# Squared keys in two float32r parts, and two modulation pairs summed by TensorE in column groups

**Profile.** How to read it: one execution, slowest core, us unless ns; L and a number is a source line. 1 busy time by engine, 2 the same in 40 slices (tenths; PEclk the granted TensorE clock), 3 DMA queues, 4 the chain that set the end, 5 groups by cost and what they waited for, 6 DMA issues and landing times.

```text
span 566.2 us, 9551 instructions; the slowest of 8 cores (561.8 to 566.2 us)
## 1 busy us (share of the span) xinstructions
PE 551.0 (97%) x3740; PEld 470.3 (83%) x3740; DVE 376.1 (66%) x933; ACT 222.5 (39%) x366; POOL 65.3 (12%) x122
## 2 busy tenths in 40 slices
PE   8888999999999999999999999999999999999996
PEld 6466778887888887777877888999999999999884
DVE  5699957898795739688684986763033176555783
ACT  3655624531251125344245342323212354333761
POOL 1000000001031100500111101210100013222200
PEclk9898999999999999999999999999999999999999
DMA  7997152723347451634452137776799799999781
GB/s 210 314 328 269 52 172 75 265 71 116 131 110 224 121 187 65 179 114 142 156 160 63 33 113 224 254 223 222 224 298 322 251 317 324 327 326 328 277 292 38
DMA packets 33215, 112.07 MB, mean 198 GB/s; under 512 B 3857, under 2 KB 6609, under 8 KB 32786
## 3 DMA queue, kind: packets, MB, share of 16 engines
q1 hardware_dynamic: 24562, 87.27, 47.2%
q0 software_dynamic: 6848, 22.71, 13.0%
q10 hardware_dynamic: 1760, 1.47, 1.1%
HBM read 107.36 MB, written 2.90 MB: 195 GB/s over the span
## 4 chain that ended last, share of the span: by engine, by line
PE 90%; ACT 3%; DVE 3%; DMA 2%; issue 1%; SPq 0%; DVEq 0%; ACTq 0%
PE pB L701 24%; PE pA L746 12%; PE pB L746 10%; PE pA L701 8%; PE pX L1177 5%; PE pY L746 4%; DMA xT<-in_x 2%; PE pB L760 2%; PE pA L760 2%; PE pY L701 2%; PE pX L701 2%; PE pY L1032 1%; PE pX L1054 1%; PE pX L1002 1%; PE pA L833 1%; PE pY L1074 1%
## 5 line engine op out<-in xcount | busy, mean ns | idle before, releaser
L701 PE MATMUL pB<-h_hi,w_lo 128*128 128x512 f32 x208 | 63.6, 393 | 0.0
L701 PE MATMUL pB<-h_hi,w_hi 128*128 128x512 f32 x176 | 59.6, 419 | 4.0 <-ACT h_hi L1240 3.0
L701 PE MATMUL pB<-h_lo,w_hi 128*128 128x512 f32 x176 | 55.5, 396 | 0.0
L1664 DVE CUSTOM_DVE_ANT_0 ada_ring<-ada_ring,c_bc 128x1024 f32<-128x1024 f32 x34 | 40.2, 1217 | 11.2 <-DMA ada_ring<-in_ada 10.8
L701 PEld LDWEIGHTS pB<-h_hi,w_lo 128*128 128x128 f32 x208 | 39.0, 188 | 8.5
L701 PEld LDWEIGHTS pB<-h_hi,w_hi 128*128 128x128 f32 x176 | 30.6, 188 | 13.9 <-issue 5.1
L701 PEld LDWEIGHTS pB<-h_lo,w_hi 128*128 128x128 f32 x176 | 32.4, 188 | 9.9 <-issue 2.5
L746 PE MATMUL pA<-h_q,w_raw 128*128 128x130 f32 x320 | 39.9, 277 | 0.1
L746 PEld LDWEIGHTS pA<-h_q,w_raw 128*128 128x128 f32 x320 | 37.5, 190 | 2.1 <-issue 1.6
L637 POOL DMA_DIRECT2D ada_ring<-in_ada x16 | 11.6, 723 | 171.0 <-DVE mod_raw L1664 132.1
L746 PE MATMUL pB<-h_q,w_raw 128*128 128x130 f32 x224 | 28.0, 278 | 0.2 <-ACT g_vT L1296 0.2
(11 more groups left out here) (471 smaller groups left out, 1161.8 us busy)
## 6 DMA issues: line engine op xcount, KB each, us to landing
w_raw<-in_w_in SPq DMA_DIRECT2D x52, 512.0 KB, 4.7
w_raw<-in_w_up SPq DMA_DIRECT2D x44, 512.0 KB, 7.4
ada_ring<-in_ada POOLq DMA_DIRECT2D x16, 1024.0 KB, 5.8
down_raw<-in_w_down SPq DMA_DIRECT2D x22, 512.0 KB, 7.8
ada_place<-in_ada SPq DMA_DIRECT2D x6, 1024.0 KB, 23.4
w_raw<-in_w_branch SPq DMA_DIRECT2D x12, 512.0 KB, 5.6
w_raw<-in_w_out SPq DMA_DIRECT2D x8, 512.0 KB, 6.8
xT<-in_x SPq DMA_DIRECT2D x3, 1024.0 KB, 10.7
```

Of the source, the lines that this page charges most:

```text
L701: ins = mm(dst[:, hf * HALF:(hf + 1) * HALF], w[:, k, :], h[:, k, hf * HALF:(hf + 1) * HALF], start=start, stop=stop)
L1664: return v.tensor_tensor_reduce(out=tile, in0=tile, in1=c_bc[:], scale=1.0, scalar=0.0, op0=MUL, op1=ADD, accum_out=mod_raw[:, n:n + 1])
```

**Timings so far.**

| what | before |
|---|---|
| median of 3 runs (their times) | 567.94 us (599.93, 567.43, 567.94) |
| the profiled execution: time, span of its slowest core | 568.0 us, 566.2 us |
| spans of all cores | 561.8 to 566.2 us |
| TensorE busy | 551.0 us, 97% of the span |
| VectorE busy | 376.1 us, 66% |
| ScalarE busy | 222.5 us, 39% |
| modulation rows on VectorE (`ada_ring<-ada_ring,c_bc`, 34 of them) | 40.2 us, mean 1217 ns |
| DMA, mean over the span | 198 GB/s |

**Computes.**

```python
c_act = jax.nn.silu(c)
mod = (c_act @ ada_w[l] + ada_b[l])[:, None, :]          # 1024 x 6144 weights
sh1, sc1, gt1, sh2, sc2, gt2 = jnp.split(mod, 6, axis=-1)
h = rms_norm(x, norm1_g[l]) * (1.0 + sc1) + sh1
proj = h @ w_in[l]                                        # all three mixers and the gates
...
k = rms_norm(k.reshape(Bn, S, DIFF_HEADS, 2, DIFF_DH), k_g)   # mean of k*k over 64 channels
...
x = x + gt1 * (merged @ w_out[l])
h = rms_norm(x, norm2_g[l]) * (1.0 + sc2) + sh2
x = x + gt2 * conv_gated_mlp(h, ...)
```

**Modification.**

`k_sums` multiplies two float32r parts in place of one float32 array: ScalarE writes the square of the keys a second time, rounded to float32r (`d_sqh`), VectorE subtracts that from the full square (`d_sql`, in `key_squares`), and TensorE adds the products of both parts. For heads 0 and 2 `k_sums` moves from step 4 to step 5 of the value window. VectorE's pairs of modulation rows move behind the maxima of the scores in the heads. In the opening, the modulation of tiles 1 and 2 is summed by TensorE: a silu of `c`, repeated over 32 columns (`c_rep`), is the stationary side, the weights stream past it in four column groups, ScalarE copies the result to `mod_rows`, and two products with a column of ones bring it onto the partitions. The weights of these tiles come in another layout (`ada_t`), and `keep_clock` has 8 products for 14.

```diff
@@ -311,6 +313,8 @@
     n_rstd = st.new("n_rstd", [P, T])
     c_row = st.new("c_row", [1, D])
     lr_w = st.new("lr_w", [P, KD, LR_COLS])
+    c_rep = st.new("c_rep", [P, KD, LR_COLS])
+    mod_rows = st.new("mod_rows", [P, len(MOD_PE), 2 * P])
     squares = [x_sq[:, k] for k in range(4)] + [n_full[:, 0], n_full[:, 1], x_sq[:, 0], x_sq[:, 1]]
     lr_raw = st.new("lr_raw", [P, KD, GLA_LR])
     sc_b1 = st.new("sc_b1", [P, KD])
@@ -360,8 +364,10 @@
     d_wT = df.new("d_wT", [P, 8, NQ])
     d_v = df.new("d_v", [P, 8, P])
     d_sq = nc.alloc_sbuf_tensor_at("d_sq", [P, T], F32, offset=BASE + df.at)
+    d_sql = nc.alloc_sbuf_tensor_at("d_sql", [P, T], F32R, offset=BASE + df.at)
     df.at += 4 * T
     d_var = nc.alloc_sbuf_tensor_at("d_var", [P, T], F32, offset=BASE + df.at)
+    d_sqh = nc.alloc_sbuf_tensor_at("d_sqh", [P, T], F32R, offset=BASE + df.at)
     d_rs = nc.alloc_sbuf_tensor_at("d_rs", [P, T], F32, offset=BASE + df.at + 4 * T)
     d_s = df.new("d_s", [P, 2, T])
     d_qs = df.new("d_qs", [P, 3, NQ])
@@ -546,6 +552,8 @@
             if k == 0:
                 for n in range(2):
                     sp.dma_start(ada_first[0][:, n], ada_pairs[0][:, n]).then_inc(s(f"row_loaded{KD * n}"), 16)
+            elif k in MOD_PE:
+                sp.dma_start(ada_first[k], a["ada_t"][k - 1]).then_inc(s(f"row_loaded{k}"), 16)
             else:
                 sp.dma_start(ada_first[k], ada_pairs[k]).then_inc(s(f"row_loaded{k}"), 16)
             if k == 0:
@@ -930,6 +938,24 @@
             return {first: lambda: inner(no), first + 2: lambda: gla_out(no), first + 4: lambda: gla_sums(no)}
 
 
+        def modulation_sums(k):
+
+            pe.wait_ge(s("cols_ready"), 2)
+            pe.wait_ge(s(f"row_loaded{k}"), 16)
+            for kd in range(KD):
+                c, r0 = kd % 4, LR_GROUPS[kd % 4]
+                ins = mm(pA[r0:r0 + LR_COLS, HALF:HALF + 2 * P], c_rep[:, kd, :], ada_first[k][:, kd // 4, 2 * P * c:2 * P * (c + 1)],
+                         start=(kd < 4), stop=(kd >= 4))
+            ins.then_inc(s("mod_summed"), 1)
+
+        def modulation_turn(k):
+
+            pe.wait_ge(s("mod_rows"), k)
+            for n in range(2):
+                ins = mm(pA[:, HALF + 2 * P + 2 * k + n:HALF + 2 * P + 2 * k + n + 1], mod_rows[:, k - 1, P * n:P * (n + 1)], ones[:, 0:1],
+                         start=True, stop=True)
+            ins.then_inc(s("mod_turned"), 1)
+
         def low_rank(k):
 
             pe.wait_ge(s("nrm_full"), k + 1)
@@ -956,15 +982,23 @@
                 with_hi(name, k)
             if k > 1:
                 split_products(LAGGED, k - 1)
+            if k == 1:
+                modulation_sums(2)
             low_rank(k)
+            if k == 0:
+                modulation_sums(1)
+            elif k == 1:
+                modulation_turn(2)
             pe.wait_ge(s("h_ready"), k + 1)
             for name in STARTUP:
                 with_lo(name, k)
+            if k == 0:
+                modulation_turn(1)
             if k == 1:
                 pe.wait_ge(s("w_split"), 3)
                 split_products(LAGGED, 0)
             if k == 0:
-                keep_clock(pY, 14)
+                keep_clock(pY, 8)
         split_products(LAGGED, KD - 1)
 
         def gates_and_values():
@@ -1049,9 +1083,13 @@
                 pe.wait_ge(s("d_hwT_copied"), h)
             else:
                 pe.wait_ge(s("g_o_copied"), GLA_HEADS)
-            pe.wait_ge(s("d_sqk_ready"), h + 1)
-            for hf in range(2):
-                ins = mm(pX[:, hf * HALF:(hf + 1) * HALF], half_ones[:], d_sq[:, hf * HALF:(hf + 1) * HALF], start=True, stop=True)
+            pe.wait_ge(s("d_sqk_ready"), 2 * h + 1)
+            for n, part in enumerate((d_sqh, d_sql)):
+                if n:
+                    pe.wait_ge(s("d_sql_ready"), h + 1)
+                for hf in range(2):
+                    half = slice(hf * HALF, (hf + 1) * HALF)
+                    ins = mm(pX[:, half], half_ones[:].bitcast(F32R), part[:, half], start=(n == 0), stop=(n == 1))
             ins.then_inc(s("d_ssk_full"), 1)
 
         def values_turned(h):
@@ -1099,9 +1137,9 @@
                 s5_step[step](q)
             if h:
                 halo_total(h - 1)
-            mid = {4: lambda: k_sums(h)}
+            mid = {4 if h % 2 else 5: lambda: k_sums(h)}
             if h:
-                mid |= {5: lambda: values(h - 1), 7: lambda: out_sums(h - 1)}
+                mid |= {4 if h == 2 else 5: lambda: values(h - 1), 7: lambda: out_sums(h - 1)}
             if h == DH - 1:
                 def last_sums():
                     out_sums(h - 1)
@@ -1191,6 +1229,7 @@
         nc.scalar.preload_act_table(ACT.Silu)
         act.wait_ge(s("cols_in"), 16)
         act_(l_dt[:], cols[:, V["ldt"]:V["ldt"] + PAIRS], ACT.Copy).then_inc(s("cols_ready"), 1)
+        act_(c_rep[:], c_col.unsqueeze(2).to_broadcast([P, KD, LR_COLS]), ACT.Silu).then_inc(s("cols_ready"), 1)
         act.wait_ge(s("c_spread"), 1)
         act_(c_bc[:], pA[:], ACT.Silu).then_inc(s("c_ready"), 1)
         for k in range(KD):
@@ -1216,6 +1255,11 @@
                 full(act, tiles[prefix_tiles[i - (HI if i > 6 else 4)]][0])
             k0 = 1 if i < 2 else 0
             act_(hi_place(i)[:, k0:], w_raw[:, raw_slot[u], k0:], ACT.Copy).then_inc(s("w_hi_done"), 1)
+
+        def modulation_rows(k):
+
+            act.wait_ge(s("mod_summed"), k)
+            act_(mod_rows[:, k - 1], pA[:, HALF:HALF + 2 * P], ACT.Copy, scale=1 / LR_COLS).then_inc(s("mod_rows"), 1)
 
         nc.scalar.preload_act_table_set(LOG_EXP)
         act.wait_ge(s("lam_summed"), 1)
@@ -1244,8 +1288,12 @@
             act_(n_full[:, k % 2, :], xT[:, k, :], ACT.Identity, scale=t, bias=b).then_inc(s("nrm_full"), 1)
             act_(h_q[:, k, :], xT[:, k, Q0:T], ACT.Identity, scale=t, bias=b).then_inc(s("hq_ready"), 1)
             if k == 0:
-                for i in range(3):
-                    high(i)
+                high(0)
+                high(1)
+                modulation_rows(1)
+                high(2)
+            if k == 1:
+                modulation_rows(2)
             if k == 5:
                 high(3)
             if k in (2, 3, 4):
@@ -1420,19 +1468,23 @@
             src = full(act, ("dk", h))
             act_(d_k[:], src[:], ACT.Copy).then_inc(free(("dk", h)), 1)
             freed(act, ("dk", h))
+            act_(d_sqh[:], d_k[:], ACT.Square).then_inc(s("d_sqk_ready"), 1)
             act_(d_sq[:], d_k[:], ACT.Square).then_inc(s("d_sqk_ready"), 1)
             for step, q in AFTER_DK[h]:
                 s5_step[step](q)
             if h < DH - 1:
                 high(12 + 2 * h)
+            if h == 2:
+                out_squares(h - 1)
             act.wait_ge(s("d_ssk_full"), h + 1)
             d(act_(d_rs[:], pX[:], ACT.Ln, scale=1.0 / DD, bias=eps_col[:]))
             w()
             act_(d_rs[:], d_rs[:], ACT.Exp, scale=-0.5).then_inc(s("d_rsk"), 1)
             act.wait_ge(s("d_rsk"), 2 * h + 1)
             act_(d_var[:], d_rs[:], ACT.Square).then_inc(s("d_rsk"), 1)
+            if h % 2:
+                out_squares(h - 1)
             if h:
-                out_squares(h - 1)
                 out_rstd(h - 1)
             src = full(act, ("dv", h))
             if h == 0:
@@ -1713,16 +1765,28 @@
         for i in range(2):
             low_part(i, 0, 1).then_inc(s("w_first"), 1)
         normed(1)
+        def scales_of_sums(k):
+
+            dve.wait_ge(s("mod_turned"), k)
+            sums = pA[:, HALF + 2 * P + 2 * k:HALF + 2 * P + 2 * k + 2]
+            TT(mod[:, k:k + 1], sums[:, 0:1], col("adab", k), ADD)
+            STT(scale1[:, k:k + 1], sums[:, 1:2], sc_b1[:, k:k + 1], col("n1", k), ADD, MUL).then_inc(s("mod_ready"), 1)
+
         lo(0)
-        normed(2)
-        modulation(1)
         for i in range(2):
             low_part(i, 1, KD).then_inc(s("w_split"), 1)
+        scales_of_sums(1)
+        normed(2)
+        low(2)
         lo(1)
-        low(2)
-        modulation(2)
+        normed(3)
+        dve.wait_ge(s("row_loaded3"), 16)
+        d(ada(M_SH1 + 3, ada_first[3][:, 0, :]))
+        scales_of_sums(2)
+        one(ada(M_SC1 + 3, ada_first[3][:, 1, :]))
+        scales(3)
         for k in range(2, KD):
-            if k < KD - 1:
+            if 2 < k < KD - 1:
                 normed(k + 1)
                 modulation(k + 1)
             lo(k)
@@ -2027,6 +2091,11 @@
             TT(d_wT[:, 0:HKB, 0:HALO], d_e[:, 0:HALO, :].rearrange("p c k -> p k c"), d_e[:, HALO:HC, :].rearrange("p c k -> p k c"),
                ADD).then_inc(s("d_hwT_copied"), 1)
 
+        def key_squares(h):
+
+            dve.wait_ge(s("d_sqk_ready"), 2 * h + 2)
+            TT(d_sql[:], d_sq[:], d_sqh[:].bitcast(F32), SUB).then_inc(s("d_sql_ready"), 1)
+
         for h in range(DH):
             if h:
                 weights(h - 1)
@@ -2044,9 +2113,11 @@
             if h:
                 halo_weights(h - 1)
             if h % 2:
```

(17 more changed lines are left out.)

**Forecast.** TensorE, busy 97% of the span, was taken to bound the kernel. Opening 3.8 us plus key sums 3.2 less 1.0 for new waits gave 6.0 us saved: 561.9 us, range 559.3 to 565.8.

**Outcome.** Run time went up by 1.2%.

| | before | after |
|---|---|---|
| median, us | 567.94 | 574.53 |
| the profiled execution, us | 568.0 | 574.53 |
| its spans by core, us | 561.8 to 566.2 | 563.3 to 572.6 |
| TensorE busy, us | 551.0 | 552.6 |

The ratio of after to before is 1.0115, with a 95% interval of 1.0079 to 1.015: the kernel became 1.2% slower, about 6.5 us, where 6.0 us less had been forecast. Some executions of every kernel are disturbed on one die (up to 599.93 us before); the medians count them, the ratios leave them out, and each ratio is to the kernel before as it was timed beside that run.

A forecast was written before the change was run, and what follows sets the result against it.

The forecast's parts named there:

- the opening: Before the heads: TensorE summing modulation rows in VectorE's place saves 3.8 us, from an earlier third tile and a fuller clock.
- the key sums: In each head: four float32r products take 0.92 us in place of two four-pass float32 ones; 0.8 us saved, 3.2 in four.
- The allowance for new waits: In the heads: 1.0 us set against the gains, as the shortened value window leaves the copies behind it less slack.
- The strongest way to a slower kernel: Each head: VectorE subtracts 3 us late, TensorE stands 12 us, end at 573 us; slower by over 2% given 0.01.
- the earlier third tile: In the opening: TensorE starts the third modulation tile at 42.4 instead of 44.54 us, a gain of 2.1 us.
- The 1.7 us of the clock: Opening, 42 to 56 us: granted clock was 0.88 behind an idle gap; without the gap 12% of 14 us comes back.

**Why the prediction was wrong.**

The prediction was 561.9 us, 6.0 less than before, from 3.8 us in the opening, 3.2 in the key sums and 1.0 set aside for new waits. Measured were 574.53 us, a ratio of 1.0115 (1.0079 to 1.015).

**The main cause** of the slower kernel is a part of the change that the sum left out: VectorE's pairs of modulation rows, moved behind the score maxima. With that move alone in the kernel before, the ratio was 1.0198, 2% slower. With the heads' pairs all put back into the changed kernel it was 1.0014. With only head 0's pair put back into the changed kernel it was 0.9977, where the changed kernel had 1.0115. The way is this. GpSimd issues the loads of these rows, and each waits until VectorE has used the rows before. When head 0's pair went behind the maxima in VectorE's queue, GpSimd stood 31.7 to 34.8 us for it where it had stood 21.1 to 22.7. Behind that load in its queue were the transfers of the second S5 quarter; they came late, then the scan on VectorE, then the key norm behind the scan, then TensorE, by 1.5 to 4.3 us. With GpSimd's load put behind those transfers, and nothing else changed, the ratio fell to 1.0015 and the stretch of heads 1 to 3 from 140.8 to 136.7 us; the cores without a stall had 131.1 there with all pairs put back, so the other part of the loss came with VectorE's own order. With the pairs behind the maxima TensorE still waited 1.7 us for late weights and 1.1 us for late maxima of the halo scores, and with the pairs put back it did not.

**The clock made it larger.** Behind the 4.3 us gap on the slowest core TensorE was granted half its clock for 15 us, which cost 7.4 us more. From 240 to 300 us the granted clock was 1.00 on cores 0 and 1, 0.94 to 0.97 on five others and 0.86 on this one. That is most of why single cores of the changed kernel took 563.3 and 572.6 us in one execution, and why the span of the slowest grew by more (6.4 us, 572.6 for 566.2) than the mean of the cores (3.6 us, 567.5 for 563.9).

**The allowance for new waits, 1.0 us, is the step that failed.** The prediction set it aside for the heads, and it was judged from head 0's two new instructions, the second square and the subtraction. Those cost TensorE nothing that the trace shows: the subtraction was done 0.4 us before it was needed, and with the key sums as before the ratio stayed at 1.0112. The waits came from the moved rows. Where 1.0 us had been set aside, heads 1 to 3 grew by 7.3 us in the mean of the cores, from 133.5 to 140.8, though the new key sums alone should have made them 2.4 shorter: 9.7 us of new waits and lost clock.

**The strongest way to a slower kernel was the wrong one.** It let VectorE reach the subtraction 3 us late in each head. VectorE was late, but for a scan that hung on a DMA.

**The key sums: right in size.** 0.8 us a head, 3.2 in four, had been forecast. They fell from 1.73 to 0.94 us. With all pairs put back, the four cores without a stall took 131.1 us in heads 1 to 3, where all took 133.5 before: 2.4 us for three heads. In the changed kernel itself that gain did not show: heads 1 to 3 took 140.8 us, and 141.1 with the old sums put back.

**The opening: right in kind, too large.** 3.8 us were forecast, 2.1 from the earlier third tile and 1.7 from the clock. In the mean of the cores it was 2.3, and 1.4 with the opening changed alone. The earlier tiles gave 1.4 us, by the cores whose clock had not fallen before. The 1.7 us of the clock were read from one core, whose clock was 0.88 from 42 to 56 us. Cores 1, 2, 3 and 6 had that to get back; cores 0, 4, 5 and 7 had 1.00 from 41 to 60 us in the same execution, and had nothing. How many cores fall is not fixed: with the pairs moved alone and the old opening, all eight had 0.76 from 41 to 48 us.

**What stays open.** The forecast was a ratio of 0.989 (561.9 for 567.94), so the moved pairs, worth 1.0115 against 1.0014, explain about half of the miss. With all of them put back, the ratio was 1.0014 though half of the cores took 556.4 to 558.0 us. On the others VectorE got head 1's rows 6.5 to 9.3 us after their load was issued, in place of 5.1 to 5.3, and TensorE waited for the maxima (2.3 to 3.4 us on cores 0, 3 and 7, 0.5 on core 5) and fell to half clock. With the opening changed alone these loads took 5.2 to 7.1 us, and TensorE had no such wait and took 133.4 us on every core. So the stall needs something that the kernel with all pairs put back has beyond that opening: the new key sums, a pair of rows that went from ahead of `gla_out(0)` to behind it (a move that the diff shown leaves out), or these together. No run has either alone. The Trainium skill, "DMA: Bandwidth & Descriptors", section "Issuing engines are not separate DMA queues", says that transfers issued by different engines run on the same 16 DMA engines and interleave; the trace agrees as far as a weight load issued 1.3 us behind the rows on core 3 overlaps with them. But on core 1 the weight load comes 1.3 us behind the rows too, so this is not what sets the two apart. Why core 3 got 158 GB/s from 260 to 262 us, with its DMA engines busy 97% of the time, where core 1 got 408, was not tried.

**What to carry to other kernels.**

Moving an instruction "off the critical path" on one engine moves also whoever waits for it: look up each semaphore that it raises, and read in the other engine's queue what stands behind that wait. Here a row sum whose result is needed only behind the mixers held up the issue of transfers that were needed at once. On eight cores the slowest counts, so a saving on every core can be worth nothing when some of them still meet a gap that drops the clock; and a clock loss read from one core's trace has to be looked for on all before it goes into a sum.

**What the runs showed that was not expected.**

- The price of a gap is out of proportion to it, and its length alone does not tell it: 4.3 us of waiting were followed by 15 us at half clock (7.4 us lost), 2.5 us, with all pairs put back, by about 10 us near half clock (0.51 from 269 to 277 us, 0.59 to 280). Core 1 of the changed kernel waited 1.7 us in the same head and kept 1.00 from 240 to 300 us. With all pairs put back core 5 waited only 0.5 us for the maxima, did 14 products of 4 columns in 1.72 us, and was then granted 0.51 for 7.0 us (269.6 to 276.6 us), in all of which TensorE was busy.
- With all pairs put back, the same load of 1 MB reached VectorE 5.3 us after its issue on core 1 and 8.5 us on core 3 of the same execution (255.41 to 263.93 us).
- Before the change the stretch of heads 1 to 3 took 133.5 to 133.6 us on all eight cores, though VectorE waited 0.4 to 1.7 us for the same load there: with slack behind it, such spread did not reach TensorE.
